# Loading and splitting x in whole rows, values ahead of keys, and row 6 stored by two accumulating transfers

## The chip, the core and the metric

One core of a Trainium2 chip runs the kernel. The metric is the device time of one execution in microseconds; the median of three runs before the change is 708.93 us (708.61 to 708.93). The core's engines are TensorE (PE: matmuls; PEld its weight loads), VectorE (DVE), ScalarE (ACT), GpSimd (POOL) and SyncE (SP), which here only issues transfers (DMAs).

## What is computed

A residual block on x of 1024 rows by 1024 columns, in float32. One projection gives queries, keys, values and gates of two attention branches:

```
h = x @ w_in + b_in
q_a, k_a, v_a, gate_a, q_b, k_b, v_b, gate_b, mg_a, mg_b = split(h)
o_a = sliding_window_attention(rope(q_a), rope(k_a), v_a, sinks) * silu(gate_a)
o_b = stick_breaking_attention(q_b, k_b, v_b) * silu(gate_b)
merged = sigmoid(mg_a) * (o_a @ w_up_a) + sigmoid(mg_b) * (o_b @ w_up_b)
out = layer_norm(2**0.25 * x + merged @ w_out, ln_g, ln_b)
```

## The kernel before

**Split operands.** TensorE multiplies a rounded format. Each float32 operand is split: ScalarE copies it into the format (the high part, x_hi or w_hi), VectorE subtracts that from the original (the low part, x_lo or w_lo). A product of two tiles is three matmuls (`mma3`, L269 to L274: hi with hi on L272, x's low part on L273, w's low part on L274). x lies transposed in SBUF: 8 blocks (KT) of 128 features, each with all 1024 rows of the sequence along the free axis, taken in two halves of 512 (HALF).

**First two tiles.** The keys' tile (K_A, index 0) and the values' tile (V_A, index 1) of branch A are computed plainly (`first_block`, L2141): 8 blocks of x by 2 tiles by 2 halves by 3 matmuls. The keys' halves collect in PSUM banks 2 and 3, the values' in banks 0 and 1. The order is: first halves of keys and values block by block, then keys' second half through all blocks, then values'. Each finished half raises half_done. SyncE issues the loads in that order (L829 to L844): the first halves of the x blocks with the tiles' weights between them in pieces of 256, 256 and 512 columns, the biases and sinks, the second halves, the rotary angles, and then the first weights of pair 0. ScalarE (L1262 to L1270) and VectorE (L1704 to L1713) split them in the same order.

**Products.** All other columns of the projection come in pairs of tiles, each by seven half-size products q instead of eight (ORDER = (1, 2, 6, 5, 7, 3, 4), a Winograd scheme). They need sums of quarters of x (`sum_raw`, `sum_hi`, `sum_lo`, for sums 1 to 4) and of weights (`weight_sums`). A product is 12 matmuls of 512 columns. Its weights pass through a ring of four slots in w_hi and w_lo (`ring_slot`, L515): `part_high` (ScalarE) and `low_part` (VectorE) fill them. At the start the ring shares its room with the first tiles' weights: products 0 and 1 take the keys' slot, 2 and 3 the values'. Products write PSUM bank q mod 2; `half_product` (L2155) has the waits:

```
                    pe.wait_ge(part_lo, q + 1)
                    if q < 2:
                        pe.wait_ge(v_read, q + 1)
                    else:
                        pe.wait_ge(bank_read, q - 1)
```

so product 0 and 1 wait until ScalarE has copied the values' halves out of banks 0 and 1 (`value_half`, L1052), and product 2 until it has read product 0 (`read_bank`, L1140, the first thing of `after(0)`).

**The handover on ScalarE** is written out by hand (L1273 to L1282): values half 0, keys' swap 0, sums 1 and 3, parts 0 and 1, sum 2, part 2, values half 1, keys' swap 1, and then `after(q)` for the products. A keys' swap (`keys_swap`, L1043) is four copies of 32 partitions by 512 out of PSUM. VectorE's list (L1714 to L1731) has the raw sums 1, 3 and 2, the low parts 0 and 1, the weights' sums and the sums' low parts.

**The end.** The output is 8 row blocks. Rows 0 to 6 are normalized by ScalarE, multiplied by the gain on GpSimd (L999) and added into the output by accumulating transfers that GpSimd issues (L1002); the bias ln_b was stored there before (L862, in the middle of the kernel). Row 6 differs: its first half goes like that (L1009, L1011), its second half is multiplied (L1013) and gets its bias (L1015) on GpSimd and is stored by SyncE (L911). Row 7 is done on VectorE in two halves of two operations each (L2122, L2131) and stored by SyncE (L914).

Of the kernel before, what the change touches and what calls it, by code (L numbers as in the profile page):

```python
# [14 lines left out]
SEQ = 1024  # L15
# [73 lines left out]
def halves_done(n, h):  # L89

    return 2 * h + n + 1


# [183 lines left out]
def build(nc, xt, xn, w, bias, cos, sin, sinks, ln_g, ln_b, out):  # L277
    with ExitStack() as ctx:
# [236 lines left out]
        def ring_slot(t, q):  # L515
            return t[:, q // 2 % 2, half(q % 2)]
# [104 lines left out]
        out_set, out_last = (x_in[KT + 2], 16), (t_hi[4], 2)  # L621
        stage_in, stage_out = ([(x_in[4 * e + u], 16) for u in range(len(STAGED))] for e in range(2))
        b11_in = [(x_in[KT + p], 16) for p in range(2)]
# [28 lines left out]
        def _(sp):  # L652
# [176 lines left out]
            for h in range(2):  # L829
                for k in range(KT):  # L830
                    if h == 0 and k < 2:
                        sp.dma_start(raw[:, k, first_piece(0)], w[k][:, first_piece(0)]).then_inc(first_in[k][0], 16)
                    if h == 0 and k == 2:
                        for n in (K_A, V_A):
                            sp.dma_start(raw[:, n, first_piece(1)], w[n][:, first_piece(1)]).then_inc(first_in[n][1], 16)
                    if h == 0 and k == 4:
                        for n in (K_A, V_A):
                            sp.dma_start(raw[:, n, half(1)], w[n][:, half(1)]).then_inc(raw_in[n], 16)
                    sp.dma_start(xr[:, k, half(h)], xt[k][:, half(h)]).then_inc(x_in[KT * h + k], 16)
                if h == 0:  # L840
                    for dst, src in ((bias_c, bias), (sink_c, sinks)):
                        sp.dma_start(dst[:], src).then_inc(const_in, 16)
# [15 lines left out]
            for s in range(STEPS):  # L858
                if s % 2 == 0 and 4 <= s < 4 + 2 * (SB - 1):
                    r = s // 2 - 2  # L860
                    at = slice(0, D) if r < SB - 2 else half(0)
                    sp.dma_start(out[r][:, at], ln_b[:, at]).then_inc(out_set[0], 16)  # L862
# [46 lines left out]
            s = SB - 2  # L909
            sp.wait_ge(ln_out, 2 * s + 3)  # L910
            sp.dma_start(out[s][:, half(1)], o_t[:, s % 4, half(1)]).then_inc(out_last[0], 16)  # L911
# [3 lines left out]
            for s in range(4):  # L915
                sp.wait_ge(*counted(out_done[s], 32 if s < 3 else 16))
            sp.wait_ge(*counted(out_last, 48))
# [3 lines left out]
        def _(pool):  # L921
# [86 lines left out]
            pool.wait_ge(ln_norm, 2 * s + 1)  # L1008
            pool.tensor_tensor(y[:, half(0)], made_row(s, 0), g_bc[:, half(0)], ALU.mult).then_inc(ln_out, 1)  # L1009
            pool.wait_ge(ln_out, 2 * s + 1)  # L1010
            pool.dma_start(out[s][:, half(0)], y[:, half(0)], accum_op=ALU.add).then_inc(out_done[s % 4][0], 16)  # L1011
            pool.wait_ge(ln_norm, 2 * s + 2)
            pool.tensor_tensor(y[:, half(1)], made_row(s, 1), g_bc[:, half(1)], ALU.mult).then_inc(ln_out, 1)  # L1013
            pool.wait_ge(ln_out, 2 * s + 2)
            pool.tensor_tensor(y[:, half(1)], y[:, half(1)], b_bc[:, half(1)], ALU.add).then_inc(ln_out, 1)  # L1015
# [3 lines left out]
        def _(act):  # L1019
# [3 lines left out]
            def part_high(q):  # L1023
# [13 lines left out]
                if q < 4:  # L1037
                    act.wait_ge(half_done, (3, 3, 4, 4)[q])
                else:
                    act.wait_ge(product_done, q - 3)  # L1040
# [221 lines left out]
            for h in range(2):  # L1262
                for k in range(KT):
                    if h == 0 and k < 2:
                        first_weights_hi(k, 0)
                    if h == 0 and k in (2, 4):
                        for n in (K_A, V_A):
                            first_weights_hi(n, k // 2)
# [1223 lines left out]
```

## Time and profile before

| | us |
|---|---|
| median of 3 runs | 708.93 |
| the profiled execution's own time | 708.45 |
| its span in the trace | 706.4 |
| TensorE busy in the span | 694.5 |
| VectorE busy in the span | 576.3 |
| ScalarE busy in the span | 461.9 |

The span runs from the first to the last event of the profiled execution; the execution's own time has some 2 us more around it. A row of the timeline gives start, length, engine, line, operation, output and inputs, and how many instructions were merged. Matmuls overlap: each of 512 columns shows 0.39 us, while they start closer together than that.

### The profile page before, as it was taken

The page shows a single profiled execution, that of the slowest core. Times are in us where ns is not written, and L with a number is a line of the kernel's source. Part 1 is how long each engine was busy: PE and PEld are TensorE (multiplying, and loading weights), DVE is VectorE, ACT ScalarE, POOL GpSimd, SP SyncE. Part 2 cuts the span into 40 slices and gives each one's busy share as a digit, 9 for nine tenths or more (in the row PEclk, how much of TensorE's full clock was granted, in tenths as well). Part 3 has the DMA queues.
Part 4 walks back from the last instruction along what each step waited for, and adds up shares of the span by engine and source line. Part 5 has one row for each costly group of instructions (what it writes and reads, how often), then busy time and mean ns, then how long its engine had stood idle before and what let it go on. Part 6 is the DMA issues. An engine that isn't in the chain of part 4 may idle for free.

```text
span 706.4 us, 10857 instructions
## 1 busy us (share of the span) xinstructions
PE 694.5 (98%) x3938; PEld 567.4 (80%) x3938; DVE 576.3 (82%) x794; ACT 461.9 (65%) x797; POOL 112.5 (16%) x140
## 2 busy tenths in 40 slices
PE   8999999999999999999999999999999999999995
PEld 7888877777788888888878888888888888888884
DVE  6998788775898997898799885676869977899877
ACT  7954467675876866676777765666459855658432
POOL 0000000000554333233213320000000000000266
PEclk9999999999999999999999999999999999999998
DMA  8335423221669846661203121979434776688375
GB/s 299 119 89 126 115 70 108 78 62 58 231 216 209 191 160 119 144 153 57 90 15 106 61 75 66 309 266 344 147 120 120 257 221 203 195 335 337 120 120 119
DMA packets 56196, 110.04 MB, mean 156 GB/s; under 512 B 13008, under 2 KB 17616, under 8 KB 55632
## 3 DMA queue, kind: packets, MB, share of 16 engines
q1 hardware_dynamic: 49216, 89.17, 38.0%
q0 software_dynamic: 6928, 20.19, 13.2%
q8 instruction: 32, 0.52, 0.3%
q14 instruction: 20, 0.16, 0.1%
HBM read 86.27 MB, written 41.16 MB: 180 GB/s over the span
## 4 chain that ended last, share of the span: by engine, by line
PE 96%; DVE 2%; DMA 1%; issue 1%; ACT 0%; SPq 0%; POOL 0%; DVEq 0%; POOLq 0%; ACTq 0%
PE ps L272 26%; PE ps L274 26%; PE ps L273 26%; PE ps L2331 5%; PE ps L2343 5%; PE ps L2316 4%; PE ps L2260 1%; PE ps L2272 1%; PE ps L2241 1%; DMA xr<-in_xt 1%; DVE keep L1805 1%; PE ps L2295 0%; DVE o_t L2131 0%; DVE o_t L2122 0%; PE ps L2229 0%
## 5 line engine op out<-in xcount | busy, mean ns | idle before, releaser
L272 PE MATMUL ps<-x_hi,w_hi 128*128 128x512 f32 x432 | 173.6, 402 | 1.0 <-DVE x_lo L1712 0.8
L274 PE MATMUL ps<-x_hi,w_lo 128*128 128x512 f32 x432 | 168.7, 391 | 0.0
L273 PE MATMUL ps<-x_lo,w_hi 128*128 128x512 f32 x432 | 168.4, 390 | 0.0
L1595 DVE TENSOR_TENSOR w_lo<-raw,w_hi 128x512 fp32r<-128x512 f32 x142 | 96.7, 694 | 44.4 <-ACT w_hi L1041 43.8
L272 PE MATMUL ps<-t_ops,w_hi 128*128 128x512 f32 x288 | 115.1, 400 | 0.2 <-issue 0.2
L274 PE MATMUL ps<-t_ops,w_lo 128*128 128x512 f32 x288 | 112.4, 390 | 0.0
L273 PE MATMUL ps<-t_ops,w_hi 128*128 128x512 f32 x288 | 112.3, 390 | 0.0
L1805 DVE TENSOR_TENSOR_SCAN keep<-keep 128x895 f32<-128x895 f32 (+4 forms) x64 | 85.9, 1373 | 14.7 <-POOL keep L934 14.7
L272 PEld LDWEIGHTS ps<-x_hi,w_hi 128*128 128x128 f32 x432 | 81.2, 188 | 18.2 <-issue 2.7
L274 PEld LDWEIGHTS ps<-x_hi,w_lo 128*128 128x128 f32 x432 | 81.1, 188 | 17.5
L273 PEld LDWEIGHTS ps<-x_lo,w_hi 128*128 128x128 f32 x432 | 81.3, 188 | 15.0
L1041 ACT ACTIVATE w_hi<-raw 128x512 fp32r<-128x512 f32 x142 | 87.1, 629 | 3.3 <-PE ps L274 3.3
L934 POOL TENSOR_SCALAR_AFFINE_SELECT keep<-keep 128x128 f32<-128x128 f32 x64 | 45.6, 730 | 258.3 <-ACT keep L1382 258.3
L274 PEld LDWEIGHTS ps<-t_ops,w_lo 128*128 128x128 f32 x288 | 54.1, 188 | 11.6
L272 PEld LDWEIGHTS ps<-t_ops,w_hi 128*128 128x128 f32 x288 | 54.1, 188 | 11.1 <-issue 0.8
L1175 ACT ACTIVATE tmp<-ps 128x512 f32<-128x512 f32 x60 | 35.9, 599 | 40.9 <-PE ps L274 40.5
L273 PEld LDWEIGHTS ps<-t_ops,w_hi 128*128 128x128 f32 x288 | 54.2, 188 | 10.4
L1382 ACT ACTIVATE keep<-ps 128x1023 f32<-128x1023 f32 (+1 forms) x40 | 35.4, 937 | 34.4 <-PE ps L2316 34.4
L1359 ACT ACTIVATE keep<-ps 128x512 f32<-128x512 f32 x72 | 41.2, 599 | 6.0 <-PE ps L2331 6.0
L999 POOL TENSOR_TENSOR o_t<-raw,sig_m 128x512 f32<-128x512 f32 x4 | 6.3, 1599 | 238.3 <-ACT raw L1499 238.3
L1813 DVE TENSOR_TENSOR beta<-beta,keep 128x1024 f32<-128x1024 f32 (+4 forms) x48 | 43.2, 947 | 0.2 <-POOL beta L939 0.2
L2331 PE MATMUL ps<-ident,beta 128*128 128x128 f32 x288 | 41.4, 276 | 0.2 <-DVE beta L1813 0.2
(247 smaller groups left out, 1179.4 us busy)
## 6 DMA issues: line engine op xcount, KB each, us to landing
raw<-in_w SPq DMA_DIRECT2D x51, 256.0 KB, 3.1
raw<-in_w SPq DMA_DIRECT2D x20, 512.0 KB, 4.3
sig_m<-sig_d SPq DMA_DIRECT2D x16, 512.0 KB, 5.0
sig_d<-sig_m SPq DMA_DIRECT2D x28, 256.0 KB, 3.6
up_sum_d<-in_w POOLq DMA_DIRECT2D x6, 1024.0 KB, 11.0
out_sum_t_d<-in_w POOLq DMA_DIRECT2D x6, 1024.0 KB, 10.9
xr<-in_xt SPq DMA_DIRECT2D x16, 256.0 KB, 5.7
o_t<-o_d SPq DMA_DIRECT2D x8, 512.0 KB, 6.2
```

The source lines that it names most:

```text
L272: pe.matmul(out, w_hi, x_hi, start=first, stop=False, skip_group_check=goes_on)
L273: pe.matmul(out, w_hi, x_lo, start=False, stop=False, skip_group_check=goes_on)
L274: return pe.matmul(out, w_lo, x_hi, start=False, stop=last, skip_group_check=goes_on)
L934: pool.affine_select(out=kp_d, in_=kp_d, compare_op=ALU.is_gt, fill=1.0, base=0, pattern=[[1, n]], channel_multiplier=-1).then_inc(keep_cu ...
L1041: act.activation(ring_slot(w_hi, q), part_of(q), ACT.Copy).then_inc(part_hi, 1)
L1175: act.activation(tmp[:, e % 2, :], bank, ACT.Copy).then_inc(bank_read, 1)
L1359: act.activation(w_t[s % 2][:, b0:b0 + 2, :, :].rearrange("p a h t -> p (a h t)"), ps[:, 6 + at % 2, :], ACT.Copy).then_inc(turned_out, 1)
L1382: act.activation(keep[s % 2][:, h, 0:w - 1], z_both[:, h, 0:w - 1], ACT.Sigmoid, scale=-SCALE).then_inc(keep_set, 1)
L1595: dve.tensor_tensor(ring_slot(w_lo, q), part_of(q), ring_slot(w_hi, q).bitcast(F32), ALU.subtract).then_inc(part_lo, 1)
L1805: dve.tensor_tensor_scan(stick, stick, stick, 1.0, ALU.mult, ALU.bypass).then_inc(scanned, 1)
L1813: dve.tensor_tensor(beta[:, :, first:end], beta[:, :, first:end], keep[s % 2][:, :, first - 1:end - 1], ALU.mult).then_inc(w_ready, 1)
L2331: last = pe.transpose(bank[:, at:at + P], beta[:, h, P * b_:P * (b_ + 1)], ident[:])
```

## The change

Block 0 of x still comes in two halves, blocks 1 to 7 each in one transfer of 1024 columns, and ScalarE and VectorE split them in the same nine pieces (X_PIECES). The weights' pieces keep their places relative to the blocks: those for blocks 2 and 3 ahead of block 2, those for 4 to 7 ahead of block 4. The biases and sinks come behind all of x. TensorE multiplies block 0 (first halves of both tiles, then second halves), blocks 1 to 5 with both halves of both tiles, and then blocks 6 and 7 for values and after them for keys. So values' halves are complete first (half_done 1 and 2), keys' halves last (3 and 4). The ring of weights starts in the values' slot. ScalarE's handover becomes: sums 1 and 3, values half 0 and 1, parts 0 and 1, sum 2, keys' swap 0, part 2, keys' swap 1. Row 6's second half is only multiplied on GpSimd and then added into the output by an accumulating transfer of its own; the bias of row 6 is stored whole beforehand, and SyncE's store of that half is gone. Semaphores that are reused later are renumbered for the nine pieces (left out here, with a count of VectorE's that follows from it).

```diff
@@ -88,8 +88,15 @@
 
 def halves_done(n, h):
 
-    return 2 * h + n + 1
-
+
+    return h + 1 if n == V_A else h + 3
+
+
+X_PIECES = ((0, slice(0, HALF)), (0, slice(HALF, SEQ))) + tuple((k, slice(0, SEQ)) for k in range(1, KT))
+
+
+def x_piece(k, h):
+    return h if k == 0 else k + 1
 
 
 FIRST_TILE, OTHER_TILES = slice(0, P), slice(P, SEQ)
@@ -513,7 +520,7 @@
             return prob[:, b, :] if b < 3 else prob_t[:, 0, :]
 
         def ring_slot(t, q):
-            return t[:, q // 2 % 2, half(q % 2)]
+            return t[:, (q // 2 + 1) % 2, half(q % 2)]
 
         def up_raw(q):
 
@@ -826,20 +833,18 @@
                     for b in {3: (0,), 6: (1, 2, 3)}[pos]:
                         merge_gate_store(i, *BLOCKS[b])
 
-            for h in range(2):
-                for k in range(KT):
-                    if h == 0 and k < 2:
-                        sp.dma_start(raw[:, k, first_piece(0)], w[k][:, first_piece(0)]).then_inc(first_in[k][0], 16)
-                    if h == 0 and k == 2:
-                        for n in (K_A, V_A):
-                            sp.dma_start(raw[:, n, first_piece(1)], w[n][:, first_piece(1)]).then_inc(first_in[n][1], 16)
-                    if h == 0 and k == 4:
-                        for n in (K_A, V_A):
-                            sp.dma_start(raw[:, n, half(1)], w[n][:, half(1)]).then_inc(raw_in[n], 16)
-                    sp.dma_start(xr[:, k, half(h)], xt[k][:, half(h)]).then_inc(x_in[KT * h + k], 16)
-                if h == 0:
-                    for dst, src in ((bias_c, bias), (sink_c, sinks)):
-                        sp.dma_start(dst[:], src).then_inc(const_in, 16)
+            for i, (k, at) in enumerate(X_PIECES):
+                if i < 2:
+                    sp.dma_start(raw[:, i, first_piece(0)], w[i][:, first_piece(0)]).then_inc(first_in[i][0], 16)
+                if k == 2:
+                    for n in (K_A, V_A):
+                        sp.dma_start(raw[:, n, first_piece(1)], w[n][:, first_piece(1)]).then_inc(first_in[n][1], 16)
+                if k == 4:
+                    for n in (K_A, V_A):
+                        sp.dma_start(raw[:, n, half(1)], w[n][:, half(1)]).then_inc(raw_in[n], 16)
+                sp.dma_start(xr[:, k, at], xt[k][:, at]).then_inc(x_in[i], 16)
+            for dst, src in ((bias_c, bias), (sink_c, sinks)):
+                sp.dma_start(dst[:], src).then_inc(const_in, 16)
             sp.dma_start(cos_t, cos).then_inc(rope_in, 16)
             sp.dma_start(sin_t, sin).then_inc(rope_in, 16)
             sp.wait_ge(lo_done, 2)
@@ -857,9 +862,7 @@
                 after(q)
             for s in range(STEPS):
                 if s % 2 == 0 and 4 <= s < 4 + 2 * (SB - 1):
-                    r = s // 2 - 2
-                    at = slice(0, D) if r < SB - 2 else half(0)
-                    sp.dma_start(out[r][:, at], ln_b[:, at]).then_inc(out_set[0], 16)
+                    sp.dma_start(out[s // 2 - 2], ln_b).then_inc(out_set[0], 16)
                 for q in made(s):
                     after(q)
                     if s % PER_PAIR == 1 and s > 1 and q == made(s)[0]:
@@ -906,15 +909,12 @@
             sp.wait_ge(xn_in[1], 32)
             sp.dma_start(o_t[:, GROUP:SB, half(0)], xn[GROUP:SB][:, :, half(0)].rearrange("a p t -> p a t")).then_inc(xn_in[1], 16)
 
-            s = SB - 2
-            sp.wait_ge(ln_out, 2 * s + 3)
-            sp.dma_start(out[s][:, half(1)], o_t[:, s % 4, half(1)]).then_inc(out_last[0], 16)
             for h in range(2):
                 sp.wait_ge(ln_last, h + 1)
                 sp.dma_start(out[SB - 1][:, half(h)], o_t[:, (SB - 1) % 4, half(h)]).then_inc(out_last[0], 16)
             for s in range(4):
-                sp.wait_ge(*counted(out_done[s], 32 if s < 3 else 16))
-            sp.wait_ge(*counted(out_last, 48))
+                sp.wait_ge(*counted(out_done[s], (32, 32, 48, 16)[s]))
+            sp.wait_ge(*counted(out_last, 32))
 
 
         @block.gpsimd
@@ -1005,14 +1005,11 @@
             s = SB - 2
             y = o_t[:, s % 4, :]
             pool.wait_ge(*counted(out_done[s % 4], 16))
-            pool.wait_ge(ln_norm, 2 * s + 1)
-            pool.tensor_tensor(y[:, half(0)], made_row(s, 0), g_bc[:, half(0)], ALU.mult).then_inc(ln_out, 1)
-            pool.wait_ge(ln_out, 2 * s + 1)
-            pool.dma_start(out[s][:, half(0)], y[:, half(0)], accum_op=ALU.add).then_inc(out_done[s % 4][0], 16)
-            pool.wait_ge(ln_norm, 2 * s + 2)
-            pool.tensor_tensor(y[:, half(1)], made_row(s, 1), g_bc[:, half(1)], ALU.mult).then_inc(ln_out, 1)
-            pool.wait_ge(ln_out, 2 * s + 2)
-            pool.tensor_tensor(y[:, half(1)], y[:, half(1)], b_bc[:, half(1)], ALU.add).then_inc(ln_out, 1)
+            for h in range(2):
+                pool.wait_ge(ln_norm, 2 * s + h + 1)
+                pool.tensor_tensor(y[:, half(h)], made_row(s, h), g_bc[:, half(h)], ALU.mult).then_inc(ln_out, 1)
+                pool.wait_ge(ln_out, 2 * s + h + 1)
+                pool.dma_start(out[s][:, half(h)], y[:, half(h)], accum_op=ALU.add).then_inc(out_done[s % 4][0], 16)
 
 
         @block.scalar
@@ -1035,7 +1032,7 @@
                 else:
                     act.wait_ge(w_sum, 4 * i + {7: 1, 6: 2, 5: 3, 3: 4}[which])
                 if q < 4:
-                    act.wait_ge(half_done, (3, 3, 4, 4)[q])
+                    act.wait_ge(half_done, (2, 2, 4, 4)[q])
                 else:
                     act.wait_ge(product_done, q - 3)
                 act.activation(ring_slot(w_hi, q), part_of(q), ACT.Copy).then_inc(part_hi, 1)
@@ -1259,26 +1256,25 @@
                     for ab in range(2):
                         branch_hi(UP_SPLITS[q], ab)
 
-            for h in range(2):
-                for k in range(KT):
-                    if h == 0 and k < 2:
-                        first_weights_hi(k, 0)
-                    if h == 0 and k in (2, 4):
-                        for n in (K_A, V_A):
-                            first_weights_hi(n, k // 2)
-                    act.wait_ge(x_in[KT * h + k], 16)
-                    act.activation(x_hi[:, k, half(h)], xr[:, k, half(h)], ACT.Copy).then_inc(x_hi_done, 1)
+            for i, (k, at) in enumerate(X_PIECES):
+                if i < 2:
+                    first_weights_hi(i, 0)
+                if k in (2, 4):
+                    for n in (K_A, V_A):
+                        first_weights_hi(n, k // 2)
+                act.wait_ge(x_in[i], 16)
+                act.activation(x_hi[:, k, at], xr[:, k, at], ACT.Copy).then_inc(x_hi_done, 1)
             act.wait_ge(const_in, 32)
 
-            value_half(0)
-            keys_swap(0)
             sum_hi(1)
             sum_hi(3)
+            value_half(0)
+            value_half(1)
             part_high(0)
             part_high(1)
             sum_hi(2)
+            keys_swap(0)
             part_high(2)
-            value_half(1)
             keys_swap(1)
             for q in range(WINDOW_1):
                 after(q)
@@ -1701,16 +1697,15 @@
                     weight_sums(i + 1, pos == 4)
 
             dve.memset(eps_c[:], LN_EPS).then_inc(eps_set, 1)
-            for h in range(2):
-                for k in range(KT):
-                    if h == 0 and k < 2:
-                        first_weights_lo(k, 0)
-                    if h == 0 and k in (2, 4):
-                        for n in (K_A, V_A):
-                            first_weights_lo(n, k // 2)
-                    dve.wait_ge(x_hi_done, KT * h + k + 1)
-                    dve.tensor_tensor(x_lo[:, k, half(h)], xr[:, k, half(h)], x_hi[:, k, half(h)].bitcast(F32),
-                                      ALU.subtract).then_inc(x_lo_done, 1)
+            for i, (k, at) in enumerate(X_PIECES):
+                if i < 2:
+                    first_weights_lo(i, 0)
+                if k in (2, 4):
+                    for n in (K_A, V_A):
+                        first_weights_lo(n, k // 2)
+                dve.wait_ge(x_hi_done, i + 1)
+                dve.tensor_tensor(x_lo[:, k, at], xr[:, k, at], x_hi[:, k, at].bitcast(F32),
+                                  ALU.subtract).then_inc(x_lo_done, 1)
             dve.wait_ge(const_in, 32)
             dve.tensor_scalar(nsink_c[:], sink_c[:], -1.0, None, ALU.mult).then_inc(sink_set, 1)
             sum_raw(1)
@@ -2146,8 +2141,7 @@
                     pe.wait_ge(first_lo, k + n + 1)
                 elif k == 4:
                     pe.wait_ge(lo_done, n + 1)
-                if n == K_A:
-                    pe.wait_ge(x_lo_done, KT * h + k + 1)
+                pe.wait_ge(x_lo_done, x_piece(k, h) + 1)
                 wk = slice(P * k, P * (k + 1))
                 return mma3(pe, ps[:, bank, :], w_hi[:, n, wk], w_lo[:, n, wk], x_hi[:, k, half(h)],
                             x_lo[:, k, half(h)], k == 0, k == KT - 1)
@@ -2207,15 +2201,19 @@
             pe.wait_ge(masks, 1)
             keep_busy(WARM_UP)
 
-            for k in range(KT):
+            for h in range(2):
                 for n in (K_A, V_A):
-                    last = first_block(n, 0, k)
-                    if k == KT - 1:
-                        last.then_inc(half_done, 1)
-            for n in (K_A, V_A):
-                for k in range(KT):
-                    last = first_block(n, 1, k)
-                last.then_inc(half_done, 1)
+                    first_block(n, h, 0)
+            for k in range(1, KT - 2):
+                for n in (K_A, V_A):
+                    for h in range(2):
+                        first_block(n, h, k)
+            for n in (V_A, K_A):
+                for k in (KT - 2, KT - 1):
+                    for h in range(2):
+                        last = first_block(n, h, k)
+                        if k == KT - 1:
+                            last.then_inc(half_done, 1)
             for q in range(WINDOW_1):
                 product(q)
                 if NP < q <= NP + 4:
```

## Rows read from the trace of the kernel before

**Rows 1.** The page, part 1: busy time, share of the span and instructions by engine.

```profile
PE 694.5 (98%) x3938; PEld 567.4 (80%) x3938; DVE 576.3 (82%) x794; ACT 461.9 (65%) x797; POOL 112.5 (16%) x140
```

**Rows 2.** Waits of TensorE over the span: us in total, times, longest.

```profile
PE ps L2139 <- POOL ident L924: 1.6, 1, 1.6
PE ps L272 <- DVE x_lo L1712: 0.8, 1, 0.8
```

**Rows 3.** Timeline of ScalarE, first 20 us: start, us, operation, idle before it.

```profile
6.12 0.63 ACT L1270 ACTIVATE x_hi<-xr 128x512 fp32r<-128x512 f32 x1 [0.95 <-DMA xr<-in_xt]
...
8.51 1.26 ACT L1270 ACTIVATE x_hi<-xr 128x512 fp32r<-128x512 f32 x2 [0.29 <-DMA xr<-in_xt]
```

**Rows 4.** Issues of SyncE, timeline from 3.61 us; then the time to landing.

```profile
3.61 0.91 SPq L839 DMA_DIRECT2D xr<-in_xt  x2
...
xr<-in_xt SPq DMA_DIRECT2D x1, 256.0 KB, 4.9
```

**Rows 5.** Timeline of VectorE, 9 to 27 us.

```profile
9.17 1.33 DVE L1712 TENSOR_TENSOR x_lo<-xr,x_hi 128x512 fp32r<-128x512 f32 x2 [0.50 <-ACT x_hi L1270]
...
11.85 8.32 DVE L1712 TENSOR_TENSOR x_lo<-xr,x_hi 128x512 fp32r<-128x512 f32 x12
...
24.75 2.35 DVE L1527 TENSOR_TENSOR xr<-xr 128x1024 f32<-128x1024 f32 x2
```

**Rows 6.** Timeline of TensorE, 10 to 35 us.

```profile
10.01 0.47 PE L272 MATMUL ps<-x_hi,w_hi 128*128 128x512 f32 x1 [0.83 <-DVE x_lo L1712]
...
34.97 0.47 PE L272 MATMUL ps<-t_ops,w_hi 128*128 128x512 f32 x1 [0.22 <-issue]
```

**Rows 7.** Timeline of ScalarE, 20 to 35 us.

```profile
20.04 2.80 ACT L1049 ACTIVATE sw<-ps,bias_c 32x512 f32<-32x512 f32 x4
...
26.68 1.13 ACT L1041 ACTIVATE w_hi<-raw 128x512 fp32r<-128x512 f32 x2
27.72 1.99 ACT L1069 ACTIVATE t_ops<-xr 128x1024 fp32r<-128x1024 f32 x2
29.98 0.63 ACT L1041 ACTIVATE w_hi<-w_x 128x512 fp32r<-128x512 f32 x1 [0.27 <-DVE w_x L1586]
30.64 0.69 ACT L1054 ACTIVATE v_t<-ps,bias_c 128x512 f32<-128x512 f32 x1
31.36 2.80 ACT L1049 ACTIVATE sw<-ps,bias_c 32x512 f32<-32x512 f32 x4
34.18 0.69 ACT L1180 ACTIVATE qa<-ps,bias_c 128x512 f32<-128x512 f32 x1
```

**Rows 8.** Timeline of VectorE, the end.

```profile
699.30 1.38 DVE L2122 SCALAR_TENSOR_TENSOR o_t<-o_t,small,sig_m 128x512 f32<-128x512 f32 x1
...
700.80 1.56 DVE L2131 SCALAR_TENSOR_TENSOR o_t<-o_t,small,sig_m 128x512 f32<-128x512 f32 x1
...
703.05 0.75 DVE L2131 SCALAR_TENSOR_TENSOR o_t<-o_t,small,sig_m 128x512 f32<-128x512 f32 x1
```

**Rows 9.** Timeline of GpSimd, the end.

```profile
697.95 0.88 POOL L1011 DMA_DIRECT2D out<-o_t  x1 [0.30 <-POOL o_t L1009]
698.56 1.57 POOL L1013 TENSOR_TENSOR o_t<-sig_m 128x512 f32<-128x512 f32 x1
700.21 1.60 POOL L1015 TENSOR_TENSOR o_t<-o_t,sig_m 128x512 f32<-128x512 f32 x1
```

**Rows 10.** Windows: length, busy us by engine, granted clock, DMA share, GB/s.

```profile
5.50:6.00 0.50, 0.50 (x5) 0.50 (x4) 0.42 (x2) 0.00 (x0) 0.00 (x0) 1.00 0.55 143
...
14.00:16.00 2.00, 2.00 (x10) 1.66 (x9) 1.91 (x3) 1.84 (x3) 0.00 (x0) 1.00 1.06 392
```

**Rows 11.** Row 7's two stores (L914): time from issue to landing.

```profile
DMA to landing us min/median/max: 2.0/2.1/2.1
```

**Rows 12.** Accumulating transfers of rows 0 to 5 (median), and of row 6's first half.

```profile
out<-o_t POOLq DMA_DIRECT2D x6, 512.0 KB, 5.3
...
out<-o_t POOLq DMA_DIRECT2D x1, 256.0 KB, 4.0
```

**Rows 13.** Windows behind the last matmul; the granted clock is the third number from the end.

```profile
698.00:702.00 4.00, 0.00 (x0) 0.00 (x0) 3.71 (x6) 0.29 (x1) 3.73 (x3) 1.00 0.87 164
702.00:704.00 2.00, 0.00 (x0) 0.00 (x0) 1.77 (x3) 0.00 (x0) 0.00 (x0) 0.54 0.67 252
```

More of the change, by code:

```diff
@@ L620, in build @@
         out_done = ((sem("out_done0"), 0), (sem("out_done1"), 0), (up_summed, 16 * 8), (wo_summed[0], 16 * 8))
-        out_set, out_last = (x_in[KT + 2], 16), (t_hi[4], 2)
+        out_set, out_last = (x_in[KT + 3], 0), (t_hi[4], 2)
         stage_in, stage_out = ([(x_in[4 * e + u], 16) for u in range(len(STAGED))] for e in range(2))
-        b11_in = [(x_in[KT + p], 16) for p in range(2)]
+        b11_in = [(x_in[KT + 1 + p], 0) for p in range(2)]
         stage_hi, stage_lo = ((t_lo[t], 2) for t in (1, 2))
@@ L1519, in sum_raw @@
                     if t == 1:
-                        dve.wait_ge(x_lo_done, 2 * KT)
+                        dve.wait_ge(x_lo_done, len(X_PIECES))
                         dve.tensor_tensor(o, x_raw(0, 1, i), o, ALU.subtract).then_inc(t_raw[t], 1)
```

## The prediction

> **What bounds the kernel now.** The page's first part comes first: TensorE is busy 98% of the span [rows 1]. The waits of TensorE come next: the one wait of size behind the warm-up is 0.8 us for VectorE's x_lo [rows 2], so TensorE runs through from about 10 us to the last product. A change then moves the time by what it adds to TensorE's waits, and by what it does behind the last matmul. I therefore read the timeline at three places: the first 10 us, the handover from the two first tiles to the products (26 to 35 us), and the end.
>
> *First 10 us.* ScalarE's copy of x block 2 starts at 8.51 us, when that transfer lands [rows 3, 4]; VectorE's low part follows at 9.17 [rows 5], and TensorE goes on at 10.01 with 12 matmuls behind it [rows 6]. The two first tiles are 96 matmuls (2 tiles, 2 halves, 8 blocks, 3 passes). The pitch comes from the products: 34.97 less 10.01 is 24.96 us for 84 + 24 = 108 matmuls, one restart of 0.24 us and the wait of 0.2 us that the handover has; 24.5 / 108 = 0.227 us. The first tiles so end at 10.01 + 0.24 + 84 x 0.227 = 29.3 us, products 0 and 1 at 29.3 + 24 x 0.227 = 34.75.
>
> *Handover.* Product 2 starts at 34.97 [rows 6]. It needs bank_read 1: ScalarE must have read product 0 (it starts that at 34.18, 0.69 us, so until 34.87 [rows 7]). So ScalarE's list already holds TensorE here, by 0.2 us. The list is full from 26.68 on: two parts, two halves of sum 2, part 2, values half 1, four copies of keys' swap 1 (2.80 us), the read [rows 7]. The other swap was done early, at 20.04 [rows 7], under keys' first half, at no cost.
>
> *End.* VectorE's four operations on row 7 set it. Two run slow: 1.38 and 1.56 us against 0.75 for the last one [rows 8]. In both, GpSimd works on row 6 beside them: its multiplication until 698.56 + 1.57 = 700.13 and its addition until 701.81 [rows 9]; each of the two slow operations ends 0.55 us after one of these.
>
> **The change part by part.**
>
> *Whole rows of x.* Up to block 1's second transfer nothing moves: the first block's first half and second half take the places of blocks 0 and 1, with the same bytes and weights ahead. Then one transfer of 512 KB (block 1) takes the place of two weight pieces of 128 KB and x block 2's 256 KB: the same 512 KB. Those landed at 3.61 + 4.9 = 8.5 us [rows 3, 4]. The engines stood partly idle there: 0.55 of their time and 143 GB/s in 5.5 to 6 us, against 392 GB/s later [rows 10]. One issue instead of three, and rows of 4 KB instead of 1 KB, should fill that: 512 KB at 392 GB/s is 1.3 us, behind the second half's landing at about 6.1 (ScalarE starts it at 6.12 [rows 3]), which gives 7.4 at best. I take 7.7, near that end since the idle share speaks for it; bounds 7.4 and 8.5. Behind the landing the conversion costs more: ScalarE 1.04 us (1.99 for two, pitch 0.98 [rows 7]) instead of 0.64, VectorE 1.2 (2.35 for two [rows 5]) instead of 0.69, and 0.2 us of handing on. TensorE goes on at 7.7 + 2.45 = 10.15, again with 12 matmuls done: **+0.15 us** (bounds -0.15 and +0.95). Behind that each block gives TensorE 12 x 0.227 = 2.7 us of work for 512 KB, which come in 1.3 us; no further wait. First tiles end at 29.4.
>
> *Last conversion.* VectorE ends x_lo at 11.85 + 8.32 = 20.17 now [rows 5]. The last transfer should land some 0.9 us earlier (the idle engines filled), and its two conversions are 0.9 us longer: 20.2 again, bounds 19.6 and 21.1. Nsink and three sums behind it are unchanged; sum 3 is ready 4.6 us later, at 24.8, and ScalarE is through it by 25.9. The constants now land behind x, by about 19 us; their reader comes at 20.2, so nothing. Seven issues fewer on SyncE are hidden either way.
>
> *Values ahead of keys.* Values are complete 12 matmuls (2.7 us) ahead of the end, their first half 3 matmuls before that: 29.4 - 3.4 = 26.05. From there ScalarE must do, in this order: values half 0 and 1 (0.70 each), parts 0 and 1 (1.04), sum 2 (1.99), swap 0 (2.82), part 2 (0.66), swap 1 (2.82), read of product 0 (0.69) [rows 7]: 11.4 us, until 37.5. Product 0 itself finds parts and values in time (part 0's low part near 28.7, needed at 29.4), and so does product 1. But product 2 waits for that read: 37.6 instead of 29.4 + 5.45 = 34.85, a stall of 2.7 us. Swap 0 has lost its cover: keys' first half is complete only at 28.7 and stands on ScalarE between sum 2 and the read. Against now: 37.6 - 34.97 = **+2.6 us**, which contains the +0.15. It moves with the restart, or with the last conversion if that is later than 20.3. Queued behind the late read are parts 3 and 4; product 3 at 40.5 needs the low part 3 at about 38.7, sum 1's low part at 38.1 and the read of product 1 at 39.1: all in time, and so are later ones. Nothing gives the stall back: TensorE's later waits sum to under 1 us [rows 1, 2] and the engines they name follow TensorE.
>
> *Weights' slots.* The ring starts in the values' slot; same copies, same sizes: nothing.
>
> *Row 6.* The bias of row 6 comes whole into the output in the middle of the kernel, 256 KB more beside unhurried transfers: nothing. GpSimd's addition goes, and with it what VectorE's 1.56 us waits for: that operation should take 0.75, **-0.8 us** for row 7's end, and 703.80 becomes 703.0; the store lands 2.0 later [rows 11], at 705.0. The new accumulating transfer is issued at 700.13 + 0.3 = 700.4 and lands 4.0 later, like its sister of the same size [rows 12], at 704.4: not last. Bounds: 5.3, as for whole rows [rows 12], gives 705.7 against 705.8 now, a gain of 0.1; the other end is 0.8. I take 0.8, by the row of equal size. SyncE's store of half 1 and its issue go, and nothing waited for SyncE there.
>
> The page SBUF — State Buffer of the Trainium skill says (section "SBUF: two separate sides") that GpSimd and a VectorE operation with two SBUF inputs hold one shared port pair, each for a whole instruction; by that the 0.75 follows. It says too that descriptors which GpSimd writes can starve behind VectorE's work, which speaks against this part; it is rival C.
>
> **Sum.** +2.6 - 0.8 = +1.8 us. The profiled execution took 708.45 (span 706.4 and 2.05 around it), 0.48 below the median of 708.93; the same +1.8 on the median gives **710.7**. Its own range: restart -0.3 to +0.8 against my value (-0.3 from a landing at 7.4), end gain 0.1 to 0.8: +1.5 to +3.3, so 710.4 to 712.2.
>
> **Rivals.**
>
> *A, the stall is hidden, ending faster.* If ScalarE's eight swap copies went at half their pitch, as copies overlap where they are issued back to back (two parts in 1.13 us, each 0.63 long [rows 7]), the list would shrink by 2.8 us and product 2 would start at 34.95. Then only +0.15, -0.2 for the present wait and -0.8 remain: -0.85, 708.1. It decides below a pitch of about 0.4 us. Against it: four took 2.80 both times they ran. 6%.
>
> *B, it mostly evens out.* The same stall, but shorter: the first row lands by 7.4, ScalarE packs its list with smaller gaps and product 2 starts near 37.0 (+2.0). With the end's full 0.8 that is +1.2: 710.1, within what I call no change. For it: pitches below durations are seen on ScalarE. 26%.
>
> *C, row 6's second transfer comes last.* If its descriptors wait for VectorE's last operation (703.0) and the rest, 3.1 us behind the issue's 0.88, follows, it lands at 706.1, later than 705.8 now. End +0.3, sum +2.9: 711.8. Against it: the sister transfer landed in 4.0 us beside VectorE's statistics. 13%. [...]
>
> *D, the stall costs the clock.* Behind the last matmul the granted clock is 1.00 until 702 us, some 4 us of idleness, and 0.54 in the next stretch [rows 13]: 2.4 and then 1.2 GHz. A stall of 2.7 us is shorter. If it fell all the same, one product of 12 matmuls at twice the pitch costs 2.7 us: 713.4. The Trainium skill's page TensorE: Matmul & The Clock Gate ("Part 1: The HAM clock gate") says that idleness brings the lower level back. 5%.
>
> *E, it doesn't do what it says* (the first row lands as late as 8.5, whole rows filling nothing): restart 10.96, +3.4 - 0.8 = +2.6: 711.5. 10%.
>
> **Numbers.** The forecast's own case has the remaining 40%. About 0.2% (1.4 us) is what a measurement of this kernel can tell from no change, so 710.35 is the border; the forecast lies 0.35 above it, and a fifth of its own case falls below. Slower: most of the forecast (32) + C, D, E (28) + a part of B (3) = 63. No change: 8 + 20 + 2 = 30. Faster: 7. The range takes B, C and E and leaves A and D out: 709.5 to 712.2.
>
> **What would show it.** In the changed profile: a wait of TensorE of 2.5 to 3 us ahead of product 2 near 37.5, released by ScalarE's read of product 0, with eight swap copies close before it; the restart between 9.8 and 11.0; the second row-7 operation near 0.75 us instead of 1.56; row 6's second transfer landing before row 7's last store. I am wrong if product 2 starts below 36, or if the matmuls stop elsewhere.

## The result and the profile after

The change makes the kernel slower: 712.97 us median of 6 runs (712.68 to 713.13) against 708.84 us of before on the same chip, 4.1 us more, ratio 1.0057 (95% interval 1.0047 to 1.0067). The prediction was 710.7, with a range up to 712.2. The profiled execution took 713.13 us with a span of 711.4, 5.0 above the span of before; 4.7 in own time. Ratios are of executions at the usual clock: one execution of a later kernel (keys' swaps spread) took 993.76 us at a mean granted clock of 0.655 and is left out of its ratio.

The page and TensorE's waits of the changed kernel, which answer to [rows 1] and [rows 2]. What was the line triple 272 to 274 is now 279 to 281.

```profile
PE 697.1 (98%) x3938; PEld 569.3 (80%) x3938; DVE 574.6 (81%) x787; ACT 460.4 (65%) x790; POOL 110.0 (15%) x140
```

```profile
PE ps L279 <- issue: 2.9, 2, 2.6
...
PE ps L279 <- DVE x_lo L1707: 0.7, 2, 0.5
```

The same number of matmuls is busy 2.6 us longer, and one wait of 2.6 us has come. The wait has no named releaser ("issue"); the timeline of ScalarE shows what ends it, as in [rows 7]:

```profile
7.14 0.63 ACT L1266 ACTIVATE x_hi<-xr 128x512 fp32r<-128x512 f32 x1 [1.79 <-DMA xr<-in_xt]
8.41 1.06 ACT L1266 ACTIVATE x_hi<-xr 128x1024 fp32r<-128x1024 f32 x1 [0.65 <-DMA xr<-in_xt]
...
26.80 1.37 ACT L1051 ACTIVATE v_t<-ps,bias_c 128x512 f32<-128x512 f32 x2 [0.45 <-PE ps L281]
28.07 1.14 ACT L1038 ACTIVATE w_hi<-raw 128x512 fp32r<-128x512 f32 x2
29.11 2.00 ACT L1066 ACTIVATE t_ops<-xr 128x1024 fp32r<-128x1024 f32 x2
31.13 2.80 ACT L1046 ACTIVATE sw<-ps,bias_c 32x512 f32<-32x512 f32 x4
33.95 0.63 ACT L1038 ACTIVATE w_hi<-w_x 128x512 fp32r<-128x512 f32 x1
34.61 2.79 ACT L1046 ACTIVATE sw<-ps,bias_c 32x512 f32<-32x512 f32 x4
37.43 0.69 ACT L1177 ACTIVATE qa<-ps,bias_c 128x512 f32<-128x512 f32 x1
```

The list has no gap from 26.80 to the read of product 0, which ends at 38.12, and both swaps are in it. TensorE's timeline has product 2 right behind, at 38.21 instead of 34.97 [rows 6]:

```profile
10.79 0.50 PE L279 MATMUL ps<-x_hi,w_hi 128*128 128x512 f32 x1 [0.54 <-DVE x_lo L1707]
...
38.21 0.72 PE L279 MATMUL ps<-t_ops,w_hi 128*128 128x512 f32 x1 [2.61 <-issue]
38.73 0.63 PE L280 MATMUL ps<-t_ops,w_hi 128*128 128x512 f32 x1
39.16 0.63 PE L281 MATMUL ps<-t_ops,w_lo 128*128 128x512 f32 x1
...
41.70 0.40 PE L281 MATMUL ps<-t_ops,w_lo 128*128 128x512 f32 x1
```

Behind the wait the matmuls are 0.43 us apart (39.16 less 38.73), not 0.227, until the ninth. The windows say why (granted clock third from the end):

```profile
35.50:38.00 2.50, 0.10 (x1) 0.00 (x0) 2.50 (x4) 2.42 (x4) 0.00 (x0) 1.00 0.00 0
38.00:39.00 1.00, 0.79 (x2) 0.72 (x3) 1.00 (x2) 1.00 (x3) 0.00 (x0) 0.63 0.00 0
39.00:40.00 1.00, 1.00 (x3) 0.72 (x3) 1.00 (x3) 1.00 (x3) 0.00 (x0) 0.50 0.00 0
40.00:41.00 1.00, 1.00 (x4) 0.80 (x3) 1.00 (x1) 0.16 (x1) 0.00 (x0) 0.50 0.05 4
```

TensorE was granted 1.2 GHz instead of 2.4 just as it went on. Eight matmuls at 0.43 cost 8 x 0.2 = 1.6 us more.

The end, VectorE, to be held against [rows 8]; then GpSimd's multiplication and second transfer; then how long that transfer and row 7's stores (now L914 too) took to land, against [rows 12] and [rows 11]:

```profile
704.24 1.40 DVE L2117 SCALAR_TENSOR_TENSOR o_t<-o_t,small,sig_m 128x512 f32<-128x512 f32 x1
...
705.75 0.75 DVE L2126 SCALAR_TENSOR_TENSOR o_t<-o_t,small,sig_m 128x512 f32<-128x512 f32 x1
...
707.20 0.75 DVE L2126 SCALAR_TENSOR_TENSOR o_t<-o_t,small,sig_m 128x512 f32<-128x512 f32 x1
```

```profile
703.52 1.57 POOL L1010 TENSOR_TENSOR o_t<-sig_m 128x512 f32<-128x512 f32 x1
705.38 0.88 POOL L1012 DMA_DIRECT2D out<-o_t  x1 [0.30 <-POOL o_t L1010]
```

```profile
out<-o_t POOLq DMA_DIRECT2D x1, 256.0 KB, 4.3
```

```profile
DMA to landing us min/median/max: 3.0/3.2/3.5
```

The operation of 1.56 us has become 0.75, as forecast, and the transfer lands at 709.7, ahead of the last store. But row 7's two stores land 3.5 and 3.0 us after their issue, where they took 2.0 to 2.1. The gain on VectorE is given back by the stores. In the kernel before, too, another 256 KB of row 6 were under way beside them, and they were not late; that was a plain store, which landed after 2.0 us:

```profile
701.83 0.34 SPq L911 DMA_DIRECT2D out<-o_t  x1
```

### The profile page after: what moved, and what is told of

It reads as the page before. It is cut to its first block, busy times and chain, and to the rows that moved or that the text cites. A ratio compares the mean times of both kernels' runs of the same rounds, so it can differ in the third digit from the quotient of the medians.

```text
span 711.4 us, 10841 instructions
## 1 busy us (share of the span) xinstructions
PE 697.1 (98%) x3938; PEld 569.3 (80%) x3938; DVE 574.6 (81%) x787; ACT 460.4 (65%) x790; POOL 110.0 (15%) x140
## 4 chain that ended last, share of the span: by engine, by line
PE 95%; DVE 2%; issue 1%; DMA 1%; ACT 0%; SPq 0%; POOL 0%; DVEq 0%; POOLq 0%; ACTq 0%
PE ps L279 26%; PE ps L281 26%; PE ps L280 26%; PE ps L2329 5%; PE ps L2341 5%; PE ps L2314 4%; PE ps L2258 1%; PE ps L2270 1%; PE ps L2239 1%; DMA xr<-in_xt 1%; DVE keep L1800 1%; PE ps L2293 0%; DVE o_t L2117 0%; PE ps L2227 0%; DVE o_t L2126 0%
```

## The experiments

Eleven kernels, each timed in five rounds against the kernel before on the same chip (before: 708.97, 709.13 and 709.04 us median in the three groups). Ratios are against before, with 95% intervals. A difference from the changed kernel, or between kernels of two groups, is one between medians of different groups, and the kernel before itself differs by up to 0.3 us between them (708.84 to 709.13): less than that can't be read from it.

**The swaps later.** Both keys' swaps go behind reads of products.

```diff
             sum_hi(2)
-            keys_swap(0)
             part_high(2)
-            keys_swap(1)
             for q in range(WINDOW_1):
                 after(q)
+                if q < 2:
+                    keys_swap(q)
```

> The changed kernel with both keys' swaps moved behind ScalarE's reads of products 0 and 1. Theory (ScalarE's list makes the stall, and the stall takes the clock down): no wait ahead of product 2 beyond 0.3 us, granted clock 1.00 through 35 to 45 us, product 2 at about 35.6 us instead of 38.2, and 4.0 to 4.4 us less than the changed kernel, so 0.3 to 0.9 us more than before (709.1 to 709.7). Rival (the wait hangs on the late end of the keys' tile or on VectorE's low part, not on the swaps): product 2 stays later than 37 us and the time above 711. Rival (the clock falls on its own, without the stall): slow matmuls stay, time about 711.

Measured: 711.48 us (1.0028, 1.0020 to 1.0037), 1.5 below the changed kernel, not 4. Product 2 starts on time (35.30) and the clock stays at 1.00, but TensorE now waits ahead of products 3 and 4:

```profile
39.42 0.47 PE L279 MATMUL ps<-t_ops,w_hi 128*128 128x512 f32 x1 [1.23 <-DVE w_lo L1591]
...
43.61 0.47 PE L279 MATMUL ps<-t_ops,w_hi 128*128 128x512 f32 x1 [1.21 <-issue]
```

On ScalarE, the reads that these need stand right behind a swap of 2.80 us each:

```profile
35.90 2.80 ACT L1046 ACTIVATE sw<-ps,bias_c 32x512 f32<-32x512 f32 x4
38.72 0.60 ACT L1172 ACTIVATE tmp<-ps 128x512 f32<-128x512 f32 x1
...
40.00 2.80 ACT L1046 ACTIVATE sw<-ps,bias_c 32x512 f32<-32x512 f32 x4
42.83 0.69 ACT L1177 ACTIVATE qa<-ps,bias_c 128x512 f32<-128x512 f32 x1
```

The read ends at 39.32, product 3 starts at 39.42. The wait's named releaser, VectorE's w_lo, had ended at 38.8; the read is the later of the two. So both rivals fall, and my number too: a whole swap does not fit between two reads, which come every 2.7 us. The two new waits (2.4 us) are nearly as long as the one they replace (2.6); what this run saves is about the price of the slow matmuls.

**The swaps spread.** Two of the eight copies at a time.

```diff
+SWAPS_AT = (1, 4, 5, 7)
...
                 after(q)
+                if q in SWAPS_AT:
+                    n = SWAPS_AT.index(q)
+                    keys_swap(n // 2, (2 * (n % 2), 2 * (n % 2) + 1))
```

> The changed kernel with keys' eight swap copies in pairs behind ScalarE's work for products 1, 4, 5 and 7, where it idles. In the first experiment each whole swap of 2.8 us delayed the next read of a product and cost 1.2 us twice. Theory (a swap must fit between two reads): no wait of TensorE above 0.3 us behind 12 us, granted clock 1.00, and 709.0 to 709.8, which is before plus the late restart of about 0.7 us. Rival (ScalarE's list is too long in any order): waits of 1 us or more stay between 35 and 50 us, 710.5 or more.

Measured: 709.58 us (1.0005, 0.9997 to 1.0014), 3.4 below the changed kernel. On ScalarE a pair of copies fits between two reads:

```profile
37.45 1.38 ACT L1047 ACTIVATE sw<-ps,bias_c 32x512 f32<-32x512 f32 x2
38.85 0.69 ACT L1178 ACTIVATE qa<-ps,bias_c 128x512 f32<-128x512 f32 x1
```

Behind the start, no wait above 0.3 us is left; the rest against before is the restart (11.24 us in this trace). The lost cover of keys' swap and what followed from it were some 3.4 of the 4.1 us.

**The same loss without the change.** In the kernel before only swap 0 goes to the place that it has in the changed one.

```diff
             value_half(0)
-            keys_swap(0)
             sum_hi(1)
...
             sum_hi(2)
+            keys_swap(0)
             part_high(2)
```

> The kernel before, loads and matmuls' order untouched, with only keys' swap 0 moved on ScalarE from its covered place (20 us) to behind sum 2. Theory (the stall is that swap's lost cover, whatever brings x): values half 1 and the read of product 0 each come later, TensorE waits about 2.1 us ahead of product 1 and 0.7 to 0.9 us ahead of product 2, and the time is 2.4 to 2.9 us above before (711.3 to 711.8) as long as the clock stays at 1.00; a fall of the clock as in the changed kernel would add 1.5. Rival (the stall belongs to the tiles' new order, values complete late): within 0.5 us of before.

Measured: 710.74 us (1.0023, 1.0014 to 1.0032), 1.7 above before. TensorE waits 1.21 us ahead of product 1 and 0.49 ahead of product 2:

```profile
33.77 0.47 PE L272 MATMUL ps<-x_hi,w_hi 128*128 128x512 f32 x1 [1.21 <-DVE w_lo L1595]
37.26 0.47 PE L272 MATMUL ps<-t_ops,w_hi 128*128 128x512 f32 x1 [0.49 <-issue]
```

ScalarE's list shows what ends them. Values half 1 is copied until 33.63 and product 0 read until 37.17, each behind a swap:

```profile
29.45 2.80 ACT L1049 ACTIVATE sw<-ps,bias_c 32x512 f32<-32x512 f32 x4
...
32.94 0.69 ACT L1054 ACTIVATE v_t<-ps,bias_c 128x512 f32<-128x512 f32 x1
33.65 2.80 ACT L1049 ACTIVATE sw<-ps,bias_c 32x512 f32<-32x512 f32 x4
36.48 0.69 ACT L1180 ACTIVATE qa<-ps,bias_c 128x512 f32<-128x512 f32 x1
```

The mechanism is shown without whole rows or a new order of the tiles. It is smaller than I expected, for two reasons in this trace. TensorE's restart came at 10.49, not 10.01, so 0.5 us less was left to wait. And product 2 started at 37.26, where the waits that I expected put it at 37.65 (34.75 and 2.9), so ScalarE's list was 0.4 us shorter than I had reckoned. The clock stayed at 1.00 through both waits.

**Clock kept up.** TensorE transposes the identity in the stall.

```diff
             for q in range(WINDOW_1):
+                if q == 2:
+                    keep_busy(12)
                 product(q)
```

> The changed kernel with 12 transposes of the identity put into TensorE's stall, ahead of product 2 (they write a bank that nobody reads then). Theory (the fall of the clock is a cost of its own on top of the wait): product 2 starts at 38.2 to 38.4 us as in the changed kernel, but its first eight matmuls keep the 0.23 us pitch instead of 0.43, and the time is 1.4 to 1.7 us below the changed kernel, 711.3 to 711.6. Rival (the slow matmuls come from something else, such as the operands' arrival): pitch 0.43 stays and the time is that of the changed kernel.

Measured: 711.76 us (1.0034, 1.0023 to 1.0045), 1.2 below the changed kernel. Its trace has the wait and no slow matmul:

```profile
35.88 1.47 PE L2134 MATMUL ps<-ident 128*128 128x128 f32 x12
38.66 0.47 PE L279 MATMUL ps<-t_ops,w_hi 128*128 128x512 f32 x1 [1.31 <-issue]
38.97 0.40 PE L280 MATMUL ps<-t_ops,w_hi 128*128 128x512 f32 x1
```

The fall of the clock is a cost of its own, 1.2 us of medians (1.6 by the trace; this execution restarted 0.5 us later, at 11.26). One trace would not show that the transposes kept the clock, since the next run has the same wait without them and no fall behind it. The other executions bear it out: the mean granted clock of a whole execution is 0.993 to 0.995 in all six of the changed kernel, and 0.996 or 0.997 in eight of the ten here.

**x without row 6.** The changed kernel with row 6 as before.

> The changed kernel with row 6 as before. Theory (the parts are independent and row 6 is worth nothing): the time of the changed kernel within 0.3 us, 712.7 to 713.3; restart near 10.8 us, stall of 2.6 us and slow matmuls as there. Rival (row 6 is worth its 0.8): 713.8.

Measured: 712.61 us (1.0044, 1.0030 to 1.0058), but its six runs spread from 711.87 to 713.62, more than the term in question. They do not speak against a worthless row 6; the next run settles it better. Its two shortest executions (711.87 and 712.07 us) are the two with the highest mean granted clock (0.998 and 0.997; the other four have 0.994 or 0.995), so the spread is probably whether the clock fell. The trace is of use for the clock: here the same wait of 2.6 us brought no fall of the clock, while behind an earlier one of 2.0 us, at the restart, the clock fell (granted 0.64 in 12 to 13 us, 0.50 in 13 to 15).

```profile
11.31 0.50 PE L279 MATMUL ps<-x_hi,w_hi 128*128 128x512 f32 x1 [2.04 <-DVE x_lo L1715]
...
12.39 0.63 PE L280 MATMUL ps<-x_lo,w_hi 128*128 128x512 f32 x1
12.81 0.63 PE L281 MATMUL ps<-x_hi,w_lo 128*128 128x512 f32 x1
...
40.33 0.47 PE L279 MATMUL ps<-t_ops,w_hi 128*128 128x512 f32 x1 [2.62 <-issue]
```

**Row 6 alone**, on the kernel before: the hunks of the diff that touch ln_b's store, GpSimd's end and SyncE's end.

> The kernel before with the row 6 part alone. Theory (the shorter VectorE operation is given back by row 7's stores, which share the DMA engines with the second accumulating transfer): VectorE's last operation ends 0.8 us earlier behind the last matmul, the two stores of row 7 land 3.0 to 3.5 us after their issue instead of 2.0, and the time is that of before within 0.2 us (708.7 to 709.0). Rival (the gain of 0.8 stands and the changed kernel lost it elsewhere): 708.0.

Measured: 708.89 us (0.9995, 0.9987 to 1.0004), no change. VectorE's second operation takes 0.75 us and row 7's stores land after 2.7 to 3.5 us.

**Row 6 without its second transfer.** This kernel leaves out the accumulating transfer of row 6's second half, so that half keeps only the bias.

```diff
                 pool.tensor_tensor(y[:, half(h)], made_row(s, h), g_bc[:, half(h)], ALU.mult).then_inc(ln_out, 1)
-                pool.wait_ge(ln_out, 2 * s + h + 1)
-                pool.dma_start(out[s][:, half(h)], y[:, half(h)], accum_op=ALU.add).then_inc(out_done[s % 4][0], 16)
+                if h == 0:
+                    pool.wait_ge(ln_out, 2 * s + h + 1)
+                    pool.dma_start(out[s][:, half(h)], y[:, half(h)], accum_op=ALU.add).then_inc(out_done[s % 4][0], 16)
```

> The kernel before with the row 6 part, but its second accumulating transfer left out, so that the second half of row 6 keeps only the bias. Theory (that transfer is what makes row 7's stores land late): the stores land 2.0 to 2.2 us after their issue instead of 2.7 to 3.5, and the time is 0.8 to 1.0 us below the kernel before (708.0 to 708.2). Rival (the stores are late because VectorE's operations end closer together and the two stores crowd each other): landing stays near 3 us and the time near that of before.

Measured: 707.95 us (0.9986, 0.9977 to 0.9994), 0.9 below row 6 alone, 1.2 below the kernel before of its own group. Row 7's stores, issued as close together as there:

```profile
DMA to landing us min/median/max: 2.0/2.0/2.0
```

The transfer costs what the shorter operation brings. The stores do not crowd each other.

**Block 1 in halves too**, on the kernel with the spread swaps.

```diff
-X_PIECES = ((0, slice(0, HALF)), (0, slice(HALF, SEQ))) + tuple((k, slice(0, SEQ)) for k in range(1, KT))
+X_PIECES = (tuple((k, slice(HALF * h, HALF * (h + 1))) for k in range(2) for h in range(2))
+            + tuple((k, slice(0, SEQ)) for k in range(2, KT)))
```

TensorE takes block 1 as it takes block 0 here: first halves of both tiles, then second halves (edit left out, with renumbered semaphores).

> As the run with the spread swaps, and x block 1 in two halves as well, so that whole rows begin with block 2. Theory (the whole row of block 1 is what makes TensorE's restart late, since 512 KB must land and be converted before its next matmul): TensorE goes on before 9.5 us, waits under 1 us more for block 2, and the time is 0.7 to 1.2 us below the spread swaps alone (708.2 to 708.8). Rival (the DMA engines are what is late and any split of the same bytes ends alike): same time as the spread swaps alone within 0.3 us.

Measured: 708.92 us (0.9998, 0.9990 to 1.0007), 0.66 below the spread swaps alone.

```profile
8.88 0.47 PE L281 MATMUL ps<-x_hi,w_hi 128*128 128x512 f32 x1 [1.11 <-DVE x_lo L1710]
...
13.17 0.47 PE L281 MATMUL ps<-x_hi,w_hi 128*128 128x512 f32 x1
```

TensorE goes on at 8.88 and has 24 matmuls behind it when it takes block 2 at 13.17. With the whole row of block 1 (the spread swaps' trace) it restarts with 12 behind it at 11.24 and is there 0.9 us later:

```profile
14.09 0.39 PE L280 MATMUL ps<-x_hi,w_hi 128*128 128x512 f32 x1
```

The whole row of block 1 is the late restart. Whole rows from block 2 on cost nothing that the medians can tell; the last run below starts like this one, and in its trace TensorE does wait 1.11 us for block 2, until 13.73.

**Two tries for a faster kernel.** In the kernel before, keys' second swap spread behind products 4 and 5:

> The kernel before with keys' second swap in pairs behind products 4 and 5. Theory (before, ScalarE's list held product 2 by 0.2 us only): the wait ahead of product 2 goes, 0.2 us less than before, no change that can be told (708.6 to 708.9). Rival (the swap's place is worth more, because ScalarE gets ahead of later products too): 708.3 or less.

Measured: 708.73 us (0.9995, 0.9986 to 1.0003). The wait ahead of product 2 is gone. The same with row 6's second half shared between an addition of 256 columns and an accumulating transfer of the other 256:

> The kernel before with keys' second swap spread as in before_spread, and of row 6's second half 256 columns added on GpSimd and stored by SyncE, the other 256 by an accumulating transfer. Theory (the gain of the shorter addition and the cost of the transfer beside row 7's stores both go with the columns): VectorE's second operation on row 7 near 0.8 us, row 7's last store landing 2.2 to 2.7 us after its issue, 0.2 to 0.6 us below before_spread (708.1 to 708.5). Rival (any accumulating transfer at that moment costs the full 1 us): 708.7 to 708.9.

Measured: 708.76 us (0.9996, 0.9987 to 1.0005). VectorE's operation takes 1.02 us, between 0.75 and 1.56, and row 7's stores land after 2.4 to 3.2 us, between 2.0 and 3.5: gain and cost both shrink with the columns, and of the 0.2 to 0.6 us that I expected nothing is left over. Last, block1_halves with that row 6:

> block1_halves with the same row 6 as row6_quarters. Theory (the start with two halved blocks is worth nothing against the start of before, since either way the DMA engines bring the bytes): within 0.3 us of row6_quarters. Rival (whole rows from block 2 on help): 0.5 us or more below it.

Measured: 708.79 us (0.9997, 0.9988 to 1.0006), as row6_quarters. None of them can be told from before, and no complete kernel here beats it.

## Why the prediction was wrong

Its direction and its main term were right, its size was too small, and three of its steps failed: the clock, which the sum left out; the end, put at -0.8; and the restart, put at +0.15. The forecast was +1.8, in the terms +2.6 for product 2 (0.15 of it the restart) and -0.8 for the end. The trace has +3.24 for product 2, +1.6 for the clock and 0 for the end, 4.8 of the 5.0 by which the span grew.

The medians agree, each against the kernel before of its own group: the changed kernel is 4.1 above it, with the clock kept 2.8, with the swaps spread 0.5, and with block 1 halved too 0.2 below. So the clock is worth 1.3, the stall 2.3 (its trace shows the wait of 2.6 less the 0.2 of before, 2.4) and the whole row of block 1 0.7. Row 6 is worth nothing (0.1 below before). That is 4.3 given back of 4.1, as close as medians of different groups can come.

- **The stall** was rightly placed and sized: forecast 2.7 us ahead of product 2, measured 2.61, at the end of an unbroken ScalarE list of 11.3 us (forecast 11.4). Cutting the swaps into pairs behind later reads takes it away, and making only swap 0 late makes one.
- **The clock** was rival D, with 5% and outside the range, and it came. I had argued from [rows 13] that a stall shorter than the idleness behind the last matmul keeps its clock. That row was read too widely: it shows when the clock fell once. In the changed kernel it fell at the end of a wait of 2.6 us. The price that I had given, twice the pitch for 12 matmuls, was 2.7; eight matmuls made it 1.6. The Trainium skill's page TensorE: Matmul & The Clock Gate ("Part 1: The HAM clock gate") says of the slow matmuls at a kernel's start that their number varies between runs of one kernel. The traces agree: in the changed kernel's the first matmuls of 512 columns start 0.57, 0.43 and 0.40 us apart (from 6.19), while in that of the spread swaps, the same code up to there, they start 0.34 and 0.23 apart. This is by the pitch alone; the windows print a granted clock of 1.00 there in both.
- **The end**: the term -0.8 was right for VectorE and left out what the new transfer does to the last stores. I had asked only whether the transfer is last (rival C; it is not: it lands after 4.3 us, at 709.7) and not what becomes of the two plain stores that run beside it. They took 3.0 to 3.5 us instead of 2.0, and without the transfer 2.0. By what way the transfer delays them no run separates. The Trainium skill's page SBUF — State Buffer ("SBUF: two separate sides") had the port pair right, 0.75 against 1.56. What the Trainium skill's page says there of starved descriptors holds for VectorE operations in a two-port performance mode, a condition that I had left out; no starving shows here, with 4.3 us to landing against 4.0 for the sister transfer.
- **The restart** was put at +0.15 and was +0.78 between the two profiled executions. The step that failed is the landing of block 1. I took 7.7 us, near the early end, because the engines stood partly idle in 5.5 to 6 us and one transfer would fill that; it landed at 8.41, against 8.51 for block 2's half before. One transfer of the same bytes so came hardly earlier than three, while its conversion took 2.4 us instead of 1.5, as reckoned. The sum had given block 1 the engines' whole rate from 6.1 us on. But up to 8.4 us they moved 1.81 MB, where the pieces up to block 1 (weights of 2 x 128 KB, x of 2 x 256 and 512 KB) come to 1.31; the rest belongs to transfers that were issued behind it. The line is the changed kernel's DMA queue in 0 to 8.4 us: packets, MB, share of the engines:

```profile
q1 hardware_dynamic: 1054, 1.81, 66.4%
```

The transfer ahead of block 1 was later too (its conversion starts at 7.14, against 6.12 [rows 3]), but that is not the cause: in three other traces of this load order it starts at 6.15 to 6.23, and block 1 lands at 8.31 to 8.95. Restarts of the kernels with the whole row were 10.79, 10.68, 11.26, 11.31 and 11.24 us, those with halves 10.01, 10.55, 10.44, 9.86, 10.49 and 10.89: 11.06 against 10.37 on average, +0.7. The landings were at 8.69 against 8.87 on average, so 0.2 earlier where I had 0.8. My bounds (9.86 to 10.96) held the profiled execution and missed three of these five. Single executions differ by 0.6, so a single trace could not have given this term closer.

Rival E, the late landing, is what came (8.4 of its 8.5 here, 8.7 on average). With a fall of the clock and a worthless end it makes up the trace: its 3.4 for product 2 and 1.6 for the clock are 5.0, where the trace has 3.24 and 1.6. A and B did not come.

## What to carry to other kernels

Before an order is turned round, ask of each side job which cover it stands under and when its input will be complete in the new order: here 2.8 us of copies lost theirs and stood in front of the one read that the bounding engine needs. A job that must fit between two reads of a fixed cadence is best cut into pieces below the idle time between them. Price a stall of two microseconds or more of TensorE with its clock, as a possible extra; do not give a transfer the DMA engines' whole rate while others are issued behind it; and price a transfer at the end by what it does to the stores beside it, not only by its own landing.

## What the runs showed of the hardware that was not expected

- The granted clock can fall at the end of a wait of 2.6 us (about 1 us later in another kernel, behind a wait of 2.0 us) and costs 8 matmuls at 0.43 us instead of 0.227. The same wait in the same place did not do it in another execution, nor did one of 1.9 us at the restart (the kernel with the clock kept up), nor waits of 1.2 us. What decides is left open.
- An accumulating transfer of 256 KB makes two plain stores of 256 KB beside it land 0.7 to 1.5 us later (3.0 to 3.5 in the changed kernel, 2.7 to 3.5 with row 6 alone, against 2.0); one of 128 KB, 0.4 to 1.2 later. A plain store of 256 KB beside them did not.
- Transfers issued one behind the other move beside each other: when the changed kernel's block 1 had landed, 0.5 MB of later pieces had moved as well (1.81 MB against 1.31).
- With the same loads in the same order, TensorE's restart lay between 9.86 and 10.89 us in six kernels' traces. The start is not the same from execution to execution, and a term below 0.5 us there can't be read from one trace.
